# Five of sixteen attention score pairs per step issued as four 64x64 TensorE tiles

## The edit

The score pairs in the convolution stretch are issued as four tiles each: one head of the pair on each 64-row half, each half of the 128 queries on one 64-column half. Both heads' banks are waited for ahead of the first tile, and both heads are announced after the last. The other eleven pairs are as before.

```diff
-    def pe_qk(q):
+    def pe_qk(q, tiled=False):
...
+        runs, o = [], b0
+        while o < 3:
+            s0 = (i - 1 + o) % 6
+            n = min(3 - o, 6 - s0)
+            runs.append((o, s0, n))
+            o += n
+        if tiled:
+            pe.wait_ge(s_nm, max(0, 2 * (q - 1)))
+            for o, s0, n in runs:
+                for par, cc in TILES:
+                    rows, cols = slice(par * 64, par * 64 + 64), slice(cc * 64, cc * 64 + 64)
+                    m = pe.matmul(bk[par][cols, o * 128:(o + n) * 128], QT[t % 2][rows, i % 2, j, cols],
+                                  KTz[rows, par, j // 4, s0 * 128:(s0 + n) * 128], start=o == b0, stop=True,
+                                  skip_group_check=True)
+            m.then_inc(s_qk, 2)
+            return
         for par in range(2):
             pe.wait_ge(s_nm, max(0, 2 * (q - 2) + par + 1))
-            o = b0
-            while o < 3:
-                s0 = (i - 1 + o) % 6
-                n = min(3 - o, 6 - s0)
+            for o, s0, n in runs:
                 m = pe.matmul(bk[par][:, o * 128:(o + n) * 128], QT[t % 2][:, i % 2, j, :],
                               KTz[:, par, j // 4, s0 * 128:(s0 + n) * 128], start=o == b0, stop=True,
                               skip_group_check=True)
-                o += n
             m.then_inc(s_qk, 1)
...
                 for q in {2: qs[0:2], 4: qs[2:4], 5: qs[4:5]}.get(k, []):
-                    pe_qk(q)
+                    pe_qk(q, True)
```

## The program it belongs to

```python
def block(args):                       # one block of 128 queries
    kb = lax.dynamic_slice_in_dim(k_pad, idx * BLK, 3 * BLK, axis=1)
    logits = jnp.einsum('bqkgd,btkd->bkgqt', qb, kb) * scale + bias   # d = 64
    logits = jnp.where(valid, logits, NEG_INF)
    m = jnp.maximum(jnp.max(logits, axis=-1, keepdims=True), s)
    p = jnp.exp(logits - m)
    ...
```

## The kernel as it stood

| | value |
|---|---|
| measured time, median | 1687.63 us |
| profiled execution, slowest core's span | 1680.8 us |
| all cores' spans | 1670.4 to 1680.8 us |
| TensorE matmuls, busy | 1473.3 us (88%) |
| VectorE busy | 1222.7 us (73%) |
| ScalarE busy | 1165.9 us (69%) |
| score matmuls (L752), 672 of them | 129.6 us busy |
| chain that ended last: TensorE, issue, VectorE, DMA, ScalarE | 50%, 12%, 10%, 9%, 9% |

### Its profile

How to read it: one execution, slowest core, us unless ns; L and a number is a source line. 1 busy time by engine, 2 the same in 40 slices (tenths; PEclk the granted TensorE clock), 3 DMA queues, 4 the chain that set the end, 5 groups by cost and what they waited for, 6 DMA issues and landing times.

```text
span 1680.8 us, 53275 instructions; the slowest of 8 cores (1670.4 to 1680.8 us)
## 1 busy us (share of the span) xinstructions
PE 1473.3 (88%) x15728; PEld 1001.0 (60%) x15728; DVE 1222.7 (73%) x2961; ACT 1165.9 (69%) x2633; POOL 660.5 (39%) x838
## 2 busy tenths in 40 slices
PE   0688888889998999998889966899999999999996
PEld 0477777777777777777777743444444444444443
DVE  2467665448887888887778764787888887888884
ACT  4566666548888888888887763566666666666764
POOL 2001110001222222222222222577777777777775
PEclk9799999999999999999999987999999999999997
DMA  8799997248999899999999799766766776777763
GB/s 235 203 204 265 280 278 182 61 95 164 200 202 193 196 206 208 196 197 198 195 193 175 156 231 216 220 167 163 183 179 181 182 173 164 183 180 189 178 163 100
DMA packets 489060, 316.62 MB, mean 188 GB/s; under 512 B 417712, under 2 KB 424208, under 8 KB 488080
## 3 DMA queue, kind: packets, MB, share of 16 engines
q1 hardware_dynamic: 488784, 313.22, 80.1%
HBM read 139.60 MB, written 72.88 MB: 126 GB/s over the span
## 4 chain that ended last, share of the span: by engine, by line
PE 50%; issue 12%; DVE 10%; DMA 9%; ACT 9%; SPq 7%; POOL 1%; DVEq 1%; ACTq 0%; POOLq 0%
PE PJ L590 18%; PE PJ L1599 9%; PE PJ L1617 5%; PE QP L752 4%; DMA pT<-P 4%; SPq L472 3%; PE QP L1658 3%; DMA xf<-x 3%; DVE Lt L1812 3%; PE PX L658 2%; PE PX L774 2%; PE QP L658 2%; PE QP L1645 2%; DVE y L1850 2%; DMA stg<-w_in 1%
## 5 line engine op out<-in xcount | busy, mean ns | idle before, releaser
L590 PE MATMUL PJ<-hT,w_sb 128*128 128x256 bf16 x4128 | 498.6, 276 | 22.5 <-ACT xpad L902 8.2
L590 PEld LDWEIGHTS PJ<-hT,w_sb 128*128 128x128 bf16 x4128 | 400.0, 99 | 88.4 <-issue 30.9
L935 ACT ACTIVATE P<-LG,nm 128x384 bf16<-128x384 f32 (+1 forms) x512 | 306.3, 600 | 81.0 <-DMA pT<-P 50.9
L1185 DVE CUSTOM_DVE_ANT_0 LG<-QP,biasQ_sb,nsk 128x384 f32<-128x384 f32 (+1 forms) x512 | 287.8, 607 | 71.9 <-PE QP L752 61.1
L1599 PE MATMUL PJ<-wzg,hTc 128*128 128x512 bf16 x1024 | 246.8, 384 | 0.0
L1617 PE MATMUL PJ<-wo,catT 128*128 128x512 bf16 x1024 | 243.2, 382 | 0.4 <-DMA catT<-catbf 0.4
L1812 DVE SCALAR_TENSOR_TENSOR Lt<-QP,CBm 128x512 bf16<-128x512 f32 x256 | 175.5, 686 | 59.8 <-ACT QP L1721 52.1
L1599 PEld LDWEIGHTS PJ<-wzg,hTc 128*128 128x128 bf16 x1024 | 98.4, 98 | 115.6 <-issue 10.9
L1617 PEld LDWEIGHTS PJ<-wo,catT 128*128 128x128 bf16 x1024 | 99.0, 98 | 113.3 <-issue 4.0
L1721 ACT ACTIVATE QP<-QP 128x512 f32<-128x512 f32 x256 | 149.3, 584 | 16.9 <-PE QP L1658 16.8
L752 PE MATMUL QP<-KTz,QT 128*128 128x384 bf16 (+2 forms) x672 | 129.6, 292 | 19.3 <-DVE nm L1185 11.2
(11 more groups left out here) (165 smaller groups left out, 2940.2 us busy)
## 6 DMA issues: line engine op xcount, KB each, us to landing
xf<-x SPq DMA_DIRECT2D x64, 512.0 KB, 5.7
xr<-x SPq DMA_DIRECT2D x32, 512.0 KB, 4.6
os<-ob SPq DMA_DIRECT2D x31, 512.0 KB, 3.8
oc<-os SPq DMA_DIRECT2D x31, 512.0 KB, 5.4
out<-fin SPq DMA_DIRECT2D x31, 512.0 KB, 3.5
stg<-w_in SPq DMA_DIRECT2D x24, 512.0 KB, 6.5
xbcs<-xbcT SPq DMA_DIRECT2D x32, 384.0 KB, 5.2
xbc<-xbcs SPq DMA_DIRECT2D x32, 384.0 KB, 4.0
```

The costliest lines, as they stand in the source:

```text
L590: m = pe.matmul(out[:, c * 256:(c + 1) * 256].rearrange("p (a b) -> p a b", a=2), w_sb[:, kc, col + c * 128:col + (c + 1) * 128], hT[t % 3 ...
L935: ac.activation(P4[g % 3][:, (q % 2) * 2 + par, c0:384], LG[q % 4][:, par, c0:384], AF.Exp, scale=-1.0, bias=nm[m % 2][:, h:h + 1], accum_ ...
L1185: dv.tensor_tensor_reduce(out=LG[q % 4][:, par, c0:384], in0=QK[2 * (q % 2) + par][:, c0:384], in1=biasQ[:, h, c0:384], scale=-1.0, scalar ...
```

## Timing with the edit

The kernel needs nearly the same time, 0.3% more.

The change made the kernel slightly slower: 1690.55 us against 1686.44 us (medians of 20 runs each, taken in turn), a ratio of 1.003 with a 95% interval of 1.0017 to 1.0042. The forecast was 1684.0 us, range 1678.0 to 1688.5. In some executions of either kernel the cores of one die run at a lower granted clock and the time is some per cent longer; ratios and means over cores leave those out.

What follows compares the result with a forecast made beforehand. TensorE alone would give 18 us, but most is lost to waits, with the fifth pair held by VectorE; 15 times 0.2 us, and a little from looser steps, make 3.6 us: 1684.0 us, range 1678.0 to 1688.5.

Steps and rivals of the forecast that it cites:

- The matmuls shrink by 0.16 us per pair, and the shape changes go: Convolution stretches on TensorE: five pairs save 0.8 us and four shape changes 0.4 us per stretch, 18 us at most.
- 0.16 us per pair: Score pairs on TensorE: 384 columns streamed once instead of twice, 0.16 us less at the full clock.
- The first pair's gain falls into the wait for ScalarE: Ahead of a stretch's second pair: the first pair's gain is lost in the 0.48 us wait for ScalarE.
- 0.1 us comes back out of the issue time, and the third and fourth pairs give 0.4 us to the last unit: Behind the second pair: 0.1 us, 0.1 more ahead of the third; third and fourth bring the last unit about 0.4 us.
- a ScalarE chain that binds: Low bound: if ScalarE's chain were binding, the last unit's 0.6 us would count, 9 us in all.
- the last unit's 0.6 us: Last convolution unit of a stretch: 0.6 us that would count if the ScalarE chain bound, 9 us in all.
- The fifth pair starts only as much earlier as the third, and 0.2 us per step reaches the end: Fifth pair waits for VectorE's third-pair maximum; 0.2 us earlier passes through key projection, cast and state input to TensorE.
- The way to slower: Joint waits and announcements keep VectorE 0.2 us later per stretch, no issue time returns: 1690.6 us; chance of slower 0.07.

## Afterwards

### Why the prediction was wrong

**Main cause.** The kernel is 0.3% slower (1690.55 against 1686.44 us) mainly because the tiles need more instructions, 35,988 against 35,663 on TensorE. That moved the boundaries of its 256-instruction, 16 KB instruction packets so that one fell ahead of the last of twelve convolution units in a row, where TensorE ran out of program for 0.5 to 4.1 us. The twelve units took 15.90 us instead of 14.01 in the mean over the cores, and the mean over cores and runs rose by as much, from 1677.98 to 1679.89 us. Idle waits at the very start of TensorE's program, which move all its later code, show it. The kernel without any tile stops at the same unit when its code is moved by 69 instructions. The tiled kernel moved by 256, a whole packet, has the stop again (1690.9 us, 1.0009 of before with an interval of 0.9986 to 1.0032; mean over cores 1680.50 against 1678.35), and moved by 184 it has not: 1685.05 us, 0.9988 of before (0.9966 to 1.0009), mean over cores 1675.35.

The 4.5 us between 1679.89 and 1675.35 are not the price of that one stop. By the traces, 1.7 us are the twelve units. Ahead of the attention stage TensorE also stands at packet boundaries, 6.1 us per core in the tiled kernel (7.1 in the kernel before, which has the same code there) but only 2.1 us in the one moved by 184. That the time with 184 idle waits is at or below that of before is therefore no measure of what the tiles alone are worth. Two things stay open: why the slowest core rose by 4.1 us when the mean over the cores rose by 1.9, and why the kernel with full matmuls and joint waits has a mean 2.1 us below the kernel before.

**"The matmuls shrink by 0.16 us per pair, and the shape changes go."** Right. A pair went from 0.48 to 0.33 us in the timeline, two from 0.82 to 0.52, and the fourfold tiles follow the convolution's without a gap (612.62 us, 0.11 us after the tiles before them).

**"The first pair's gain falls into the wait for ScalarE."** Right: that wait grew from 0.48 to 0.75 us.

**"0.1 us comes back out of the issue time, and the third and fourth pairs give 0.4 us to the last unit."** This is the step that failed. The fourth unit began 3.88 us after the start of its stretch, before and after, and the last one at 6.07 and 6.06 us (medians over 14 stretches of eight cores). Both wait for ScalarE to copy an earlier unit's result out of the PSUM bank they write, and that copy ended 3.32 and 5.44 us after the start in either kernel. Score pairs are not in that chain, so a shorter pair only waits longer. The profile calls the wait "issue" because four more semaphore waits, satisfied for microseconds, follow the one for ScalarE at 0.106 us each (605.863, .968, 606.074, .180 us in the records), so nothing ends just ahead of the matmul. Over the attention stage the idle time by "issue" rose by 6.8 us per core and that by ScalarE by 3.6 us, against the 12 us that 15 stretches of 0.8 us lose in matmul time. The forecast named a ScalarE chain that binds, but took it as the case in which the last unit's 0.6 us would count; it is the case in which they do not.

**"The fifth pair starts only as much earlier as the third, and 0.2 us per step reaches the end."** Half right. It did wait for VectorE, but the stretch gained 0.09 us in the timeline shown (0.08 in the mean, 7.61 to 7.53 us) instead of 0.2, and behind it nothing: in that step the next stretch began 39.98 us later instead of 39.94. Waits for the transposed P grew from 5.1 to 8.2 us per core (8.0 and 6.6 in the two moved tiled kernels; 5.3 and 3.7 in the untiled ones moved by 256 and with joint waits). Why this transfer comes so late was not tried.

**The way to slower.** It was priced at 1690.6 us, which is where the kernel ended, but by another mechanism: joint waits and announcements that hold VectorE back. With full matmuls, those joint waits and 75 idle waits at the start the kernel took 1685.59 us, 0.9983 of before (0.9962 to 1.0003), and its attention stage 566.9 us against 567.0. The number agreed by chance. What was missing was any count of instructions; the change was costed as columns alone, and what more instructions do to the place of the code stood in no term.

### What to carry to other kernels

Where an engine's program is unrolled, a change that adds instructions moves all code behind it, and a gap of "issue" at a fixed instruction number in most cores is a sign that the program ran dry there. Before such a result is put down to the change, add a number of satisfied waits where the engine is idle anyway, and as a control one whole packet of them. But a shift moves every boundary, not only the one in question: here 184 waits also took away stops of 4 us elsewhere, so read the boundaries in the trace, one by one, and not the time alone. And where "issue" stands ahead of an instruction with several waits, look at when the first of them was satisfied. If that was just before, the time belongs to its releaser, and a shorter instruction ahead of it gives nothing.

### What the runs showed of the hardware

- TensorE's instructions come in 16,384-byte packets. At 798 boundaries of six cores with the change, the next instruction never started less than 1.22 us after its packet had landed. In the longest stop (core 1) the packets started at 968.73 and then only at 978.98 us, 1.8 us after TensorE had come to a stand; why so late is open. The Trainium skill, "Runtime: NRT & Kernel Launch", section "Instruction fetch mechanics", says that instruction memory is refilled in 16 KiB blocks of 256 instructions, which the trace shows too. It also calls the cost of crossing a block "mostly hidden". That holds for nine in ten of the boundaries from the attention stage on (under 0.03 us), but not for the one in the double stretch, with 4.1 us in one core, nor for some eight between 140 and 270 us, which cost 6 to 7 us per core together.
- A satisfied semaphore wait took 0.106 us of TensorE's sequencer when nothing else held it. Five in a row are 0.53 us, as long as the 20 tiled matmuls of a unit take to start.
- Four 64x64 tiles of 384 columns were started within 0.04 us of each other, and the next four 0.16 us later, at a granted clock of 1.00: all four ran side by side (612.62 to 612.82 us).
